# Attention stage of a hybrid encoder: TensorE scores tile i+2 ahead of the projection's halves instead of behind them

## The diff under test

In each step PE's scores of tile n+2 are issued ahead of the projection's halves; before, they were issued behind them. In the order of the step, the calls were turn, S5 turn, halves, score, weigh, S5 lags, and are turn, S5 turn, score, halves, weigh, S5 lags. Nothing else is altered.

```diff
--- before.py
+++ after.py
@@ -459,11 +459,11 @@
                     turn(n)
                     for p in pair_at(n):
                         pairs.turn(pe, p)
+                    if n + 2 < T:
+                        score(n + 2)
                     while done < n_halves * (n + 1) // T:
                         project(done)
                         done += 1
-                    if n + 2 < T:
-                        score(n + 2)
                     weigh(n)
                     for p in pair_at(n):
                         pairs.sum_lags(pe, p)
```

## The computation

```python
def na_rwkv_mixer(hn, w_in, w_out, rpb, mu, ...):
    proj = hn @ w_in
    q, k, v, rest = jnp.split(proj, [NA_WIDTH, 2 * NA_WIDTH, 3 * NA_WIDTH], axis=-1)
    rest = centred_token_shift(rest, mu)      # p + mu * ((left + right) / 2 - p)
    ...
    na = neighbourhood_attention(heads(q), heads(k), heads(v), rpb)   # 8 heads, 8x16 window + meta tokens
    rw = rwkv7_bidir(r, kr, vr, w_lo, a_lo, g_lo, ...)
    return jnp.concatenate([na, rw], axis=-1) @ w_out
```

## Where the time went without the edit

| | us |
|---|---|
| median of 3 runs | 2310.24 |
| lowest and highest | 2306.16, 2311.07 |
| the profiled execution's own time | 2311.23 |
| its span | 2309.4 |
| PE busy | 1863.4 (81%) |
| DVE busy | 813.6 (35%) |
| ACT busy | 428.1 (19%) |
| PE busy from 170 to 398 us | 218.93 of 228.02 |

### One profiled run, no edit

How to read it: one execution, slowest core, us unless ns; L and a number is a source line. 1 busy time by engine, 2 the same in 40 slices (tenths; PEclk the granted TensorE clock), 3 DMA queues, 4 the chain that set the end, 5 groups by cost and what they waited for, 6 DMA issues and landing times. The chain is left out here.

```text
span 2309.4 us, 40035 instructions
## 1 busy us (share of the span) xinstructions
PE 1863.4 (81%) x16276; PEld 1181.8 (51%) x16276; DVE 813.6 (35%) x1666; ACT 428.1 (19%) x982; POOL 186.9 (8%) x248
## 2 busy tenths in 40 slices
PE   4969998879999886878888785678967888888875
PEld 3736776469999663333333333557853333333323
DVE  5927885654443212111111114782022111111115
ACT  1114444622222121000000001331120000000001
POOL 0200000133333000000000001000000000000010
PEclk8979999579999896999999998898977999899997
DMA  3463442000000435999999992673515999999991
GB/s 113 135 198 114 145 143 87 17 11 4 4 4 4 173 126 202 393 421 421 424 422 422 419 423 117 237 272 115 214 52 228 424 423 421 421 422 424 421 418 60
DMA packets 121948, 548.20 MB, mean 237 GB/s; under 512 B 10960, under 2 KB 33488, under 8 KB 104784
## 3 DMA queue, kind: packets, MB, share of 16 engines
q1 hardware_dynamic: 107712, 495.07, 54.0%
q10 hardware_dynamic: 7056, 25.69, 2.9%
q0 software_dynamic: 7040, 25.43, 2.8%
HBM read 493.90 MB, written 51.48 MB: 236 GB/s over the span
## 5 line engine op out<-in xcount | busy, mean ns | idle before, releaser
L1910 PE MATMUL exp_ps_up<-moe_ring,exp_x 128*64 128x512 f32 x2048 | 506.5, 651 | 105.6 <-issue 101.9
L1910 PEld LDWEIGHTS exp_ps_up<-moe_ring,exp_x 128*64 128x64 f32 x2048 | 178.5, 149 | 406.0 <-issue 405.9
L1920 PE MATMUL exp_ps_y<-moe_ring,exp_hidden_t 128*64 128x512 f32 x1024 | 244.3, 631 | 67.1 <-DMA moe_ring<-in_moe_w 55.7
L1834 ACT ACT_TABLE_LOAD x30 | 38.5, 1283 | 901.4 <-PE exp_ps_up L1910 901.4
L1920 PEld LDWEIGHTS exp_ps_y<-moe_ring,exp_hidden_t 128*64 128x64 f32 x1024 | 87.7, 145 | 202.3 <-issue 202.0
L1751 DVE TENSOR_TENSOR exp_hidden<-exp_ps_up,exp_hidden 128x512 f32<-128x512 f32 x32 | 22.1, 692 | 320.8 <-PE exp_ps_up L1910 320.8
L1799 POOL DMA_INDIRECT exp_x_rows<-token_rows,exp_index x32 | 30.3, 948 | 1160.9 <-DVE exp_index L1684 1160.9
L2799 PE MATMUL glu_acc<-hn,glu_ring 128*128 128x264 f32 x512 | 117.8, 392 | 4.0 <-PEq L83 4.0
L1766 DVE COPY exp_y_rows<-exp_ps_y 128x512 f32<-128x512 f32 x60 | 38.7, 686 | 229.9 <-PE exp_ps_y L1920 229.9
L2799 PEld LDWEIGHTS glu_acc<-hn,glu_ring 128*128 128x128 f32 x512 | 98.4, 193 | 21.2 <-issue 4.1
L450 PE MATMUL att_acc<-hn,att_ring 128*128 128x272 f32 (+1 forms) x448 | 106.6, 392 | 0.0
(11 more groups left out here) (450 smaller groups left out, 2857.0 us busy)
## 6 DMA issues: line engine op xcount, KB each, us to landing
moe_ring<-in_moe_w SPq DMA_DIRECT2D x192, 2048.0 KB, 20.0
expert_rows<-exp_y_rows ACTq DMA_DIRECT2D x30, 512.0 KB, 10.1
s_f_rows<-att_f SPq DMA_DIRECT2D x32, 256.0 KB, 2.2
s_g_rows<-att_g_t SPq DMA_DIRECT2D x32, 256.0 KB, 2.3
s_g_t<-s_g_rows SPq DMA_DIRECT2D x16, 512.0 KB, 7.1
s_f<-s_f_rows SPq DMA_DIRECT2D x16, 512.0 KB, 6.7
glu_ring<-in_w_glu SPq DMA_DIRECT2D x16, 512.0 KB, 4.3
att_ring<-in_w_rw ACTq DMA_DIRECT2D x14, 512.0 KB, 3.6
```

Of the source, the lines that this page charges most:

```text
L1834: nc.scalar.activation(hidden[:, :], ps_1[0:2 * CAP, :], ACT.Silu).then_inc(s["silued"], 1)
L1910: last = nc.tensor.matmul(ps_up[j][mine, :], x[:, k, mine], ring[:, u, j, 512 * k:512 * (k + 1)], start=(k == 0), stop=(k == SLOTS - 1))
L1920: last = nc.tensor.matmul(ps_y[h][mine, :], hidden_t[:, f, mine], ring[:, u, 2, at:at + 512], start=(f == 0), stop=(f == FF_TILES - 1))
```

## Forecast, written ahead of the run

The prediction took TensorE (PE) to bound the attention stage; 3.5 us saved by shorter waits less 2.5 us lost to gaps made about 1 us faster, 2309 us, range 2304 to 2314.

## Measured

Run time stayed within half a per cent, up by 0.45%.

| | before | changed |
|---|---|---|
| median, 5 runs each (us) | 2307.43 | 2319.54 |
| lowest and highest | 2306.16, 2311.07 | 2318.04, 2325.59 |
| ratio, 95% interval | | 1.0045 (1.0030 to 1.0059) |
| median of a second comparison (9 and 5 runs) | 2308.44 | 2317.22 |
| its ratio | | 1.0035 (1.0021 to 1.0049) |

What follows compares the result with a forecast made beforehand.

Steps and rivals of the forecast that it cites:

- That PE is the limit and that DVE's wait for scores is mostly harmless: Attention stage: PE busy 29.16 of 30 us, DVE 25.26; DVE's 24.3 us of score waits count only where PE waits.
- a wait of 2.39 us typical: Attention stage: DVE typically waited 2.39 us for a long score while a half ran ahead of it.
- The gain of 3 to 4 us: Attention stage: earlier scores let DVE run ahead, removing some 3 to 4 us of PE's 5.2 us of waits for DVE.
- the 5.2 us: PE's waits for DVE in the attention stage: 2.6 us for normalised probabilities and 2.6 us for the S5 product g.
- The loss of 2 to 3.5 us: PE's weight-size changes: gaps at three places instead of two, 0.1 to 0.17 us in some 21 steps with full scores.
- the sum: Whole kernel: 3.5 us saved less 2.5 us lost, about 1 us faster, 0.04%.
- The later drain: Steps ending a projected tile: the half is drained 0.85 us later, so DVE waits for it and part may stay.
- its worst case: Full 0.33 us gaps, and PE waiting for ACT's lags: nothing saved, some 6 us lost, 2316 us; slower given 0.10.

## Review

### Why the prediction was wrong

A step here is the work on one of the 40 tiles, from the turning of its probabilities on PE to the next tile's. A half is 16 matmuls of the shifted projection with 128*128 weights (rows by columns); g is the S5 product that PE turns in most steps; a meta tile has 16 queries, so that its score has 16-column weights.

**The main cause.** PE sets the pace of the attention stage (busy 29.05 of 30 us in a stretch of the changed kernel), and the new order makes it change the size of its weights once more in each step with a projection half and a score. The half used to follow the turned g, both with 128*128 weights, without a gap; now a 64*128 score (or a 16-column one) stands between them. This costs 0.19 to 0.20 us a step: 20 such steps are longer by 3.88 us together, and two more pay the same beside a wait, 4.3 us of the 7.1 us that the stage lost. Three facts tie it to the size and not to the order. With scores made over 128 rows of queries and keys (both heads summed, so the result is another, with as many matmuls and columns), a step with a full score, step 5, took 7.27 us in either order (7.66 us changed and 7.47 before with 64 rows). With meta tiles, whose 16-column weights stay of another size, the order still cost 0.20 us. And with the order left alone but each full score cut, its 16 meta keys ahead of the half and the 256 window keys behind it, so that PE visits 64-row weights twice, these steps grew by 0.29 us and the kernel by 0.36%. By the number of changes of size around score and half, the same step took 7.27 us with one, 7.47 with two (before), 7.66 with three (changed) and 7.76 with four. In step 19, where the half followed a 16*16 turn even before, the number of changes is the same in both orders and so is the time, 4.82 us. The second, about as large by whole runs though not by the profiles, is the order in step 1, which runs at the low granted clock (below).

The Trainium skill, page "TensorEngine Tiling (Array Packing)", section "Key Properties", says that a change of the tiling mode, not of the tile alone, drains TensorE. The trace agrees in part. In the step of tile 14, the one whose weight loads are shown, every gap of 0.17 to 0.36 us marked "issue" stands where rows by columns of the weights change, and none where they stay. But not every change shows one: 16*64 to 128*32 has none, nor has 128*16 to 128*128 within a turn. And in most other steps the turned g has a gap of about 0.31 us behind a turn of its own size, 128*128, in either order; its cause isn't shown.

**That PE is the limit and that DVE's wait for scores is mostly harmless** held. DVE's 24.3 us of waiting for long scores went to 0.3 us, and the stage became longer. The prediction called a wait of 2.39 us typical; the mean of the 16 is 1.5 us.

**The gain of 3 to 4 us** that the prediction expected from earlier scores, by shorter waits of PE for DVE, was the first step that failed. PE's waits for DVE went from 5.2 to 3.8 us, 1.4 us less, and its waits for ACT rose by 2.4 us: PE waited 1.0 us more in all. DVE runs ahead, but only to the next thing that needs the end of a half. DVE in the changed kernel, around the step with PE's longest wait for DVE:

```profile
209.74 0.44 DVE L484 SCALAR_TENSOR_TENSOR att_scores<-att_sc,att_bias 128x272 f32<-128x272 f32 x1 [0.26 <-PE att_sc L404]
...
213.96 0.71 DVE L505 TENSOR_TENSOR att_near<-att_raw 128x528 f32<-128x528 f32 x1 [3.31 <-ACT att_raw L577]
214.86 0.77 DVE L509 SCALAR_TENSOR_TENSOR rk<-att_near,att_mu,att_rest 128x528 f32<-128x528 f32 x1 [0.19 <-ACT att_rest L587]
215.54 0.68 DVE L2422 TENSOR_TENSOR att_tmp<-att_tabs,att_b 128x512 f32<-128x512 f32 x1
216.26 0.69 DVE L2432 TENSOR_TENSOR att_g<-att_g,att_tmp 128x512 f32<-128x512 f32 x1
```

The bias is added early, and then DVE stands 3.31 us for the drained half, with the product g that PE wants two operations behind the shift (L505 and L509). PE waited 1.60 us for it, against 1.70 us before, when DVE stood 3.71 us for the score: the wait was moved from the score to the drain. The prediction named this effect and left it 1 to 2 of the 5.2 us; 3.8 us stayed.

**The loss of 2 to 3.5 us** that the prediction gave to additional gaps in PE's weight loads was the second. The mechanism was right, one additional gap per step; it was mis-sized. It was taken as 0.1 to 0.17 us in 21 steps with full scores; it measured 0.19 to 0.20 us, and more steps pay it: 18 steps have a half and a full score, all but step 19 with the additional change, and the 8 with a meta tile's score, left out of the sum, pay it as well. The half behind a change of size takes longer itself: in the step of tile 14, by PE's starts, the turned g takes 0.56 us up to the next group (0.47 us before), the half 3.65 us (3.55 us before, and 3.55 us behind a score with 128 rows), and the score 0.85 us in both. A likely reading, not shown by itself, is that the prediction priced the gap and not the first weight load behind it, no longer hidden beneath the matmul before.

**The later drain** of the halves was put by the prediction in its worst case alone, and a smaller form of it was real: PE's waits for ACT rose by 2.4 us. One of them, for the lags (sums over g that ACT copies), ACT and PE in step 30 of the changed kernel (the half of the step before ended at about 346.6):

```profile
346.76 0.61 ACT L577 COPY att_raw<-att_acc 128x256 f32<-128x256 f32 x1
...
347.39 0.17 ACT L560 COPY mix<-att_tp 64x16 f32<-64x16 f32 x1
347.58 1.04 ACT L562 COPY mix<-att_out 128x512 f32<-128x512 f32 x1
...
348.42 0.39 ACT L2499 COPY att_lags<-att_ps_g 32x240 f32<-32x240 f32 x1
...
348.95 0.63 PE L2448 MATMUL att_ps_g<-ident,att_g 128*128 128x128 f32 x4 [0.60 <-ACT att_lags L2499]
```

The drain and two copies stand ahead of the lags on ACT, and without the score behind the half PE reaches the next turned g 0.85 us sooner after the half's end. Such waits add 0.22 us in steps 15 and 35 and 0.46 us in step 30: 0.9 us. Step 20, longer by 0.59 us, is of another kind. Rows of it in the kernel before:

```profile
284.88 1.66 PE L2464 MATMUL att_ps_g<-att_f,att_first 128*32 128x128 f32 x12 [0.51 <-ACT att_g_t L2490]
287.11 0.38 PE L413 MATMUL att_tp<-ident,att_probs 128*16 128x128 f32 x1 [0.57 <-DVE att_probs L496]
```

and in the changed one:

```profile
286.81 0.43 PE L435 MATMUL att_out<-att_turned,values 16*64 16x128 f32 x2 [1.22 <-ACT att_turned L552]
...
288.33 2.02 PE L2464 MATMUL att_ps_g<-att_f,att_first 128*32 128x128 f32 x12 [0.39 <-ACT att_g_t L2490]
```

The wait for the turned tile grew from 0.36 to 1.22 us, but those for the copied g and for probabilities shrank by 0.12 and 0.57 us. Most of the rest is the clock: the granted clock was 0.50 for 3.4 us in both kernels here, from 285.3 us before and from 287.5 us in the changed kernel, and more of that lay in step 20 of the changed kernel and less in its step 21, which is 0.22 us shorter. The two steps together are longer by 0.37 us.

**Step 1** was not in the sum at all, and added 1.80 us. It runs while PE is granted 1.2 GHz. PE and its clock in windows of 1 us, in the kernel before, whose first turn was at 157.19 us:

```profile
165.00:166.00 1.00, 1.00 (x4) 0.58 0.00 0
166.00:167.00 1.00, 1.00 (x7) 1.00 0.00 0
```

and in the changed one, whose first turn was at 156.01 us:

```profile
167.00:168.00 1.00, 1.00 (x4) 0.50 0.00 0
168.00:169.00 1.00, 1.00 (x5) 0.95 0.00 0
```

The clock rose 8.6 us behind the first turn before and 12.1 us behind it after. In second profiles it was 6.1 and 9.5 us, and step 1 again took 1.80 us more. With the old order in step 1 alone it was 6.8 us, and the kernel took 2314.09 us. The three profiles with one more visit to 64-row weights in step 1 have the rise at 9.3 to 12.1 us, the five without it at 6.1 to 8.6 us. The same kernel moves by 2.5 us on its own, so the profiles alone do not show that the order delays the rise. The runs support it. The span of a run times the share of the clock that it was not granted is, by an estimate from each run's span and mean clock, 237.7 us in the 10 runs of the changed kernel, 233.3 us in the 10 with the old order in step 1 alone, and 234.2 us in 37 runs of the kernel before, with standard errors of 0.6 to 1.1 us; the mean times are 2318.9, 2314.2 and 2309.4 us. They were not all measured together; the kernel before had a mean of 2309.5 us beside the runs with the old order in step 1, and of 2309.1 us beside the later 5 of the changed kernel. So by whole runs the order of this one step seems worth some 4.7 us, about half of the 9.5 us that the change cost. The profiles show 1.8 to 2.7 us of that in step 1; where the rest is lost isn't shown. The Trainium skill, page "TensorE: Matmul & The Clock Gate", section "What you observe", says that the place of the rise varies by half a microsecond either way from run to run. That it varies, the two profiles of each kernel show, but by more: they lay 2.5 us apart.

**The account** of the 7.1 us in the first profiled pair: 4.26 us for the changes of size in 22 steps, 1.80 us in step 1 at the low clock, 0.90 us of waits for ACT in steps 15, 30 and 35, 0.37 us in steps 20 and 21 together, 0.27 us in other steps, less 0.54 us given back in step 10, where a wait for probabilities became shorter. The second pair lies 8.0 us apart, because the fall of the clock in steps 20 and 21 shows in its changed kernel alone. The medians differ by 12.1 and 8.8 us, 1 to 5 us more than the stage, and single runs of one kernel spread over 5 to 8 us; that excess is not placed in any profile, but with the old order in step 1 alone, where the stage was 4.7 us longer than before, the median was 4.4 us above the kernel before, and no such excess is left.

### What to carry to other kernels

When reordering matmuls on a TensorE that is the limit, write the rows by columns of the weights beside each group and count the places where they change; here each more cost 0.19 to 0.20 us a step, more than earlier scores gave back. Look also at the steps that run at the low granted clock: the order of one such step seemed worth about as much here, by whole runs, as that of the others together. Before valuing an earlier hand-off to another engine, look at the next thing in that engine's program that it will wait for: if that ends with the same matmuls as before, the wait only moves. Price a change of order with both the gap and the first weight load behind it, by the starts of groups in two steps with and without the change.

### What was not expected of the hardware

- One more change of the weights' size in a step cost PE 0.19 to 0.20 us at full clock, two more 0.29 us. Where a gap showed in the weight loads, it went by the columns of the matmul before it: 0.36 us behind 272, 0.33 behind 256, 0.17 behind 128. Keeping the score's weights at 128 rows, with the same columns and count of matmuls, made a step with a half 0.20 us shorter than before and 0.39 us shorter than changed.
- In the same kernel the granted clock rose 6.1 us behind the first turn in one profile and 8.6 us in another, and fell for 3.4 us in step 9 in four of the eight profiles, of either order: about 1.7 us each. Around step 20 it fell for 3.4 us in five of the eight profiles: the four with the scores ahead of the halves in all of the later steps, and one of the four with the halves first or the score cut. Whether the longer waits of PE there bring that fall isn't shown. It cost the kernel before 0.8 us, less than in step 9, as PE would have waited for probabilities anyway (1.09 us without the fall, 0.57 us with it).
